# Cached pages in three landing buffers instead of two, and another engine waiting for the last stores

### What is the reference?

```python
def nsa_sample(q, kc, vc, ks, vs, kw, vw, cmpw, cmp_pool, sel_pool, win_buf, page_table):
    ...
    past_cmp = cmp_pool[page_table].reshape((B, past) + cmp_pool.shape[2:])
    kc_full = jnp.concatenate([past_cmp[:, :, 0].astype(kc.dtype), kc], axis=1)
    vc_full = jnp.concatenate([past_cmp[:, :, 1].astype(vc.dtype), vc], axis=1)
    o_cmp, idx, valid = cmp_branch(q, kc_full, vc_full, pos, *cmpw)
    sel_rows = sel_pool.reshape((-1,) + sel_pool.shape[2:])
    ...
    o_sel = sel_attend(q, idx, valid, pos, fetch)
    wb = win_buf.shape[1]
    win_all = jnp.concatenate([win_buf.astype(kw.dtype), jnp.stack([kw, vw], axis=2)], axis=1)
    ...
    o_win, _ = attend(q, win_all[:, :, 0], win_all[:, :, 1], window_mask(pos, kpos))
```

### Which lines change?

The cached rows land in three buffers instead of two; the third is a tile of its own, page_buf, of 1024 floats on each partition. A buffer's selected keys and compressed rows now lie side by side, and each buffer has its own three semaphores. The loads of sequence s wait for the copy of sequence s - 3 instead of s - 2. In layer 0 page 4 is issued at chunk 10 instead of 11, pages 5 and 6 at chunk 11 and page 7 at chunk 12; layer 1 keeps its chunks. ScalarE issues the window keys of three sequences ahead, not of two. At the end SyncE, not GpSimd, waits for the four stores of the result.

```diff
--- before.py
+++ after.py
@@ -75,7 +75,8 @@
 FIRSTS = len(BLOCK_GATES) + OUT_PAIRS + 20 + KD // 2
 DOWN_PARTS = ((0, 8), (8, 8), (16, 6))
 DOWN_CHUNKS = 12
-PAGES_AT = ({8: (2,), 9: (3,), 11: (4, 5), 12: (6, 7)}, {8: (2, 3), 9: (4,), 11: (5, 6), 12: (7,)})
+PAGE_BUFS = 3
+PAGES_AT = ({8: (2,), 9: (3,), 10: (4,), 11: (5, 6), 12: (7,)}, {8: (2, 3), 9: (4,), 11: (5, 6), 12: (7,)})
 GATES_IN_HEADS = (1, 3)
 GLU_IN_HEADS = (5, 7, 9, 11, 13, 15)
 GLU_BEFORE = 2
@@ -174,6 +175,11 @@
 def shared(L, c):
 
     return L + 1 < DEPTH and c >= SHARED_FROM
+
+
+def loads_of(L, s):
+
+    return L * len(range(s % PAGE_BUFS, NB, PAGE_BUFS)) + s // PAGE_BUFS + 1
 
 
 def sums_made(L, c):
@@ -250,6 +256,7 @@
         qpad = sb("qpad", [P, NB * 64 + 64])
         Sf = sb("Sf", [P, 6 * SEQ])
         PT = sb("PT", [P, 2, 2, 2, SEQ])
+        page_buf = sb("page_buf", [P, 1024])
         pcwf = sb("pcw", [P, 8 * UW])
         aT = sb("aT", [P, 4, NT])
         uT = sb("uT", [P, 4, NT])
@@ -367,8 +374,9 @@
         ang = Sf[:, 0:24 * ST].rearrange("p (w k i) -> p w k i", w=3, k=8)
         hg = Sf[:, 0:4 * NSEQ * NCMP].rearrange("p (v n) -> p v n", v=2)
         PTf = PT[:].rearrange("p a b c q -> p (a b c q)")
-        kst = PTf[:, 0:1024].rearrange("p (b v g k) -> p b v g k", b=2, v=2, g=PAGES)
-        cst = PTf[:, 1024:2048].rearrange("p (b x) -> p b x", b=2)
+        page_flat = (PTf[:, 0:1024], PTf[:, 1024:2048], page_buf[:])
+        kst = [x[:, 0:512].rearrange("p (v g k) -> p v g k", v=2, g=PAGES) for x in page_flat]
+        cst = [x[:, 512:1024] for x in page_flat]
         SS = R1[:, 3072:3072 + KEYS]
         PTs = R1[:, 0:7 * P + 32]
         o_rows = R1[:, 960:1216]
@@ -411,10 +419,10 @@
         g_in = sem("g_in")
         smat_in = sem("smat_in")
         h0_in = sem("h0_in")
-        k_in = [sem("k_in0"), sem("k_in1")]
-        kw_in = [sem("kw_in0"), sem("kw_in1")]
+        k_in = [sem(f"k_in{i}") for i in range(PAGE_BUFS)]
+        kw_in = [sem(f"kw_in{i}") for i in range(PAGE_BUFS)]
         v_in = sem("v_in")
-        cmp_in = [sem("cmp_in0"), sem("cmp_in1")]
+        cmp_in = [sem(f"cmp_in{i}") for i in range(PAGE_BUFS)]
         rows_out, cmp_out = sem("rows_out"), sem("cmp_out")
         pe_in = sem("pe_in")
         conv_in = sem("conv_in")
@@ -539,16 +547,16 @@
 
             def pages(L, s):
 
-                if s >= 2:
-                    sp.wait_ge(act_freed, caches_turned(L, s - 2))
+                if s >= PAGE_BUFS:
+                    sp.wait_ge(act_freed, caches_turned(L, s - PAGE_BUFS))
                 elif L > 0:
                     sp.wait_ge(h_done, L * KD + KD)
                 for b in range(PAGES):
                     page = sp.value_load(pt_sb[0:1, s * PAGES + b:s * PAGES + b + 1], min_val=0, max_val=n_pool - 1)
-                    sp.dma_start(kst[:, s % 2, 0, b, :], sel_pool[:, ds(L * n_pool + page, 1), 0, :].rearrange("t a k -> t (a k)")).then_inc(k_in[s % 2], 16)
+                    sp.dma_start(kst[s % PAGE_BUFS][:, 0, b, :], sel_pool[:, ds(L * n_pool + page, 1), 0, :].rearrange("t a k -> t (a k)")).then_inc(k_in[s % PAGE_BUFS], 16)
                     for a in range(2):
-                        sp.dma_start(cst[64 * b:64 * b + 64, s % 2, :].rearrange("p (w a d) -> p w a d", w=4, a=2)[:, :, a, :],
-                                     cmp_pool[:, ds(L * n_pool + page, 1), a, :, :].rearrange("t l w d -> t (l w) d")).then_inc(cmp_in[s % 2], 16)
+                        sp.dma_start(cst[s % PAGE_BUFS][64 * b:64 * b + 64, :].rearrange("p (w a d) -> p w a d", w=4, a=2)[:, :, a, :],
+                                     cmp_pool[:, ds(L * n_pool + page, 1), a, :, :].rearrange("t l w d -> t (l w) d")).then_inc(cmp_in[s % PAGE_BUFS], 16)
 
             for L in range(DEPTH):
                 for m, (name, i) in enumerate(CHUNKS[L]):
@@ -623,6 +631,7 @@
                                          (768, D, dve_freed, V_BASE[DEPTH] + 1)):
                 sp.wait_ge(freed, count)
                 sp.dma_start(y_rows[:, :, c0:c1], xrows[:, 0:2, c0:c1]).then_inc(y_out, 16)
+            sp.wait_ge(y_out, 64)
 
         def dmas_of(name):
             return 2 if name in ("cmp", "w_a", "glu", "up") else 1
@@ -832,7 +841,6 @@
                 await_(cmp_out, DEPTH * 16)
                 await_(states_out, DEPTH * 64)
                 await_(conv_out, DEPTH * 144)
-                pool.wait_ge(y_out, 64)
 
 
         @block.tensor
@@ -955,19 +963,19 @@
 
                     s, what = divmod(j, 2)
                     if what == 0:
-                        pe.wait_ge(k_in[s % 2], L * 2 * 16 * (NB // 2) + 2 * 16 * (s // 2 + 1))
-                        pe.wait_ge(kw_in[s % 2], L * 16 * (NB // 2) + 16 * (s // 2 + 1))
+                        pe.wait_ge(k_in[s % PAGE_BUFS], 2 * 16 * loads_of(L, s))
+                        pe.wait_ge(kw_in[s % PAGE_BUFS], 16 * loads_of(L, s))
                         bank = act_bank()
                         for b in range(2):
                             for g in range(PAGES):
                                 c = (2 * b + g) * P
-                                last = pe.transpose(bank[:, c:c + P], kst[:, s % 2, b, g, :], ident)
+                                last = pe.transpose(bank[:, c:c + P], kst[s % PAGE_BUFS][:, b, g, :], ident)
                         last.then_inc(act_ready, 1)
                     else:
-                        pe.wait_ge(cmp_in[s % 2], L * 4 * 16 * (NB // 2) + 4 * 16 * (s // 2 + 1))
+                        pe.wait_ge(cmp_in[s % PAGE_BUFS], 4 * 16 * loads_of(L, s))
                         bank = act_bank()
                         for c in range(0, 4 * P, P):
-                            last = pe.transpose(bank[:, c:c + P], cst[:, s % 2, c:c + P], ident)
+                            last = pe.transpose(bank[:, c:c + P], cst[s % PAGE_BUFS][:, c:c + P], ident)
                         last.then_inc(act_ready, 1)
 
                 def sum_squares(n):
@@ -1673,13 +1681,13 @@
                 win = A["cache_win"].rearrange("l s (b t) v g d -> t (l s) b v (g d)", b=PAGES)
 
                 def window_keys(s):
-                    act_.dma_start(kst[:, s % 2, 1, :, :], win[:, ds(L * NB + s, 1), :, 0, :]
-                                   .rearrange("t a b k -> t (a b) k")).then_inc(kw_in[s % 2], 16)
+                    act_.dma_start(kst[s % PAGE_BUFS][:, 1, :, :], win[:, ds(L * NB + s, 1), :, 0, :]
+                                   .rearrange("t a b k -> t (a b) k")).then_inc(kw_in[s % PAGE_BUFS], 16)
 
                 if L > 0:
                     act_.wait_ge(h_done, L * KD + KD)
                 if L > 0:
-                    for s in range(2):
+                    for s in range(PAGE_BUFS):
                         window_keys(s)
                 std(L, 0)
                 if L == 0:
@@ -1699,8 +1707,8 @@
                     bank = take(base)
                     if what == 0:
                         fn(keys[:, s, 0:2 * PAST], bank[:]).then_inc(act_freed, 1)
-                        if s + 2 < NB:
-                            window_keys(s + 2)
+                        if s + PAGE_BUFS < NB:
+                            window_keys(s + PAGE_BUFS)
                     else:
                         pairs(bank, s).then_inc(act_freed, 1)
 
@@ -1776,7 +1784,7 @@
                             else:
                                 last = fn(dst, src)
                         last.then_inc(act_freed, 1)
-                    if L == 0 and jobs < 2:
+                    if L == 0 and jobs < PAGE_BUFS:
                         window_keys(jobs)
                     if jobs >= LAG[L]:
                         cache_rows(jobs - LAG[L])
```

### Where does the old version spend its time?

One profiled execution on the slowest core, in us unless ns is written; L12 is line 12 of the kernel. 1 busy time (PEld: TensorE's weight loads), 2 busy tenths in 40 slices (PEclk: granted clock), 3 DMA queues, 4 the chain that ended last, 5 costly groups with the idle time before them and its releaser, 6 DMA issues.

```text
span 1069.9 us, 21424 instructions
## 1 busy us (share of the span) xinstructions
PE 1040.7 (97%) x8275; PEld 924.0 (86%) x8275; DVE 753.7 (70%) x1711; ACT 323.4 (30%) x1021; POOL 236.1 (22%) x384
## 2 busy tenths in 40 slices
PE   8999899999999999999999999999999999999996
PEld 6888787778899999999888778877788999999995
DVE  5999824656788887896644868267487888885673
ACT  5445523450221122111245363255212111110021
POOL 5854410102251111100332534010022111120000
PEclk9999999999999999999999999999999999999999
DMA  9745662523585565444556447426245655544431
GB/s 236 223 120 139 189 204 93 169 90 119 157 192 158 164 170 165 153 154 132 173 145 179 115 135 235 141 76 183 93 144 148 168 158 159 170 162 153 147 123 42
DMA packets 218262, 162.57 MB, mean 152 GB/s; under 512 B 25408, under 2 KB 212254, under 8 KB 218080
## 3 DMA queue, kind: packets, MB, share of 16 engines
q1 hardware_dynamic: 208928, 145.72, 46.4%
q0 software_dynamic: 4480, 13.27, 4.4%
q10 hardware_dynamic: 4752, 2.20, 0.8%
HBM read 157.94 MB, written 7.58 MB: 155 GB/s over the span
## 4 chain that ended last, share of the span: by engine, by line
PE 84%; DVE 10%; issue 2%; ACT 1%; DMA 1%; SPq 1%; DVEq 0%; ACTq 0%
PE bank_dve L874 35%; PE bank_act L874 26%; PE bank_dve L1453 13%; DVE kT L2250 2%; PE bank_dve L1250 1%; PE bank_act L1326 1%; PE bank_o L1341 1%; DVE pcw L2257 1%; DVE Sf L2239 1%; PE bank_o L1293 1%; DVE vpast L2253 1%; DVE vpast L2247 1%; DVE Sf L2254 1%; DVE sg L2483 1%; PE bank_act L1117 1%
## 5 line engine op out<-in xcount | busy, mean ns | idle before, releaser
L874 PE MATMUL bank_act<-xn,ring 128*128 128x264 f32 x720 | 164.8, 387 | 0.9 <-ACT kall L1601 0.9
L874 PEld LDWEIGHTS bank_act<-xn,ring 128*128 128x128 f32 x720 | 135.1, 190 | 26.8 <-issue 4.8
L874 PE MATMUL bank_dve<-sg,vpast 128*128 128x132 f32 x1056 | 129.3, 278 | 0.0
L874 PEld LDWEIGHTS bank_dve<-sg,vpast 128*128 128x128 f32 x1056 | 122.5, 190 | 1.6 <-DVE R L2600 0.4
L874 PE MATMUL bank_dve<-xn,ring 128*128 128x132 f32 (+1 forms) x768 | 97.7, 281 | 0.0
L874 PEld LDWEIGHTS bank_dve<-xn,ring 128*128 128x128 f32 x768 | 92.8, 190 | 1.6
L874 PE MATMUL bank_dve<-sg,ring 128*128 128x132 f32 (+1 forms) x496 | 71.2, 291 | 2.7 <-DVE sg L2483 2.7
L874 PEld LDWEIGHTS bank_dve<-sg,ring 128*128 128x128 f32 x496 | 64.3, 190 | 4.9 <-DVE sg L2483 2.9
L874 PE MATMUL bank_act<-uT,ring 128*128 128x264 f32 x272 | 64.9, 391 | 0.0
L874 PEld LDWEIGHTS bank_act<-uT,ring 128*128 128x128 f32 x272 | 50.4, 190 | 12.3 <-issue 3.0
L874 PE MATMUL bank_act<-ring,xn 128*128 128x256 f32 (+1 forms) x256 | 60.5, 389 | 0.0
(11 more groups left out here) (517 smaller groups left out, 2144.8 us busy)
## 6 DMA issues: line engine op xcount, KB each, us to landing
ring<-in_w_up_dram SPq DMA_DIRECT2D x88, 512.0 KB, 5.1
ring<-in_w_in_dram SPq DMA_DIRECT2D x28, 1024.0 KB, 5.8
ring<-in_w_down_dram SPq DMA_DIRECT2D x16, 1024.0 KB, 5.2
ring<-in_w_glu_dram SPq DMA_DIRECT2D x16, 512.0 KB, 4.3
ring<-in_w_o_dram SPq DMA_DIRECT2D x8, 1024.0 KB, 5.3
ring<-in_w_ple_gate_dram SPq DMA_DIRECT2D x8, 1024.0 KB, 5.2
ring<-in_w_down_dram SPq DMA_DIRECT2D x8, 768.0 KB, 4.4
PT<-in_cache_cmp_dram SPq DMA_DIRECT2D x64, 64.0 KB, 2.5
```

What stands on the lines that cost most here:

```text
L874: ins = pe.matmul(out, lhsT, rhs, start=(k == 0), stop=(k == nk - 1))
```

### How long did it take before?

| | before |
|---|---|
| time, median of 3 runs | 1074.48 us (1071.97 to 1083.49) |
| span of the profiled execution | 1069.9 us |
| TensorE matmul busy | 1040.7 us (97%) |
| VectorE busy | 753.7 us (70%) |
| ScalarE busy | 323.4 us (30%) |
| GpSimd busy | 236.1 us (22%) |
| granted TensorE clock, mean | 0.998 |
| DMA, mean over the span | 152 GB/s |

### What was expected?

The prediction took TensorE, busy 97% of the span, to bound the kernel. From 1074.5 us it took 2.0 us for the page and 0.5 us for the end, giving 1072.0 us, between 1067.5 and 1077.5.

### Faster or slower?

The kernel now needs 0.65% less time.

| | before | after |
|---|---|---|
| time, median (20 runs of each) | 1075.40 us (1071.97 to 1084.19) | 1070.97 us (1065.67 to 1075.25) |
| span of the profiled execution | 1069.9 us | 1064.8 us |
| issue of the last store, in the trace | 1061.71 us | 1062.20 us |
| from there to the end of the span | 8.2 us | 2.6 us |

The ratio of the times is 0.9935, with a 95% interval of 0.9916 to 0.9955: about 7 us, or 0.65%, faster (4.8 to 9.0 us by the interval). The two medians alone lie 4.4 us apart and the two means 6.2: the times of one kernel spread over some 10 us. In the two traces the span shrinks by 5.1 us, and the last two rows of the table say where: the last store goes out half a microsecond later than before, and the end comes 5.6 us sooner behind it.

A forecast was written before the change was run, and what follows sets the result against it.

The forecast's parts named there:

- the end: After the last store: moving the wait for the stores to another engine saves up to 1 us, counted as 0.5 us.
- the page: Layer 0's last page: TensorE's 2.78 us of waiting before its transposes go with three buffers; 2.0 us counted as kept.
- The rival: Around 120 to 140 us: earlier loads delay one weight chunk by 5.8 us, ending about 1077.8 us; over 1% slower: 0.04.
- The third load of window keys in layer 1: ScalarE in layer 1: the extra load costs about 0.5 us ahead of 0.9 us idle, so nothing is lost.

### Why was the prediction right on the time and wrong on where it comes from?

**The main cause.** The kernel became 0.65% faster (ratio 0.9935, interval 0.9916 to 0.9955) above all because GpSimd no longer waits for the result's stores, and its drain, an instruction with which each engine closes the program, no longer stands at the end. The drain takes GpSimd 5.46 us, and the program ends only when every engine has drained. Before the change it ran from 1064.2 to 1069.7 us, behind the landing of the last store, with the other engines idle; after it, from 1035.9 to 1042.5 us, beside TensorE's work. From the issue of the last store to the end of the span it was 8.2 us before and is 2.6 us after. With the wait moved alone, and the pages left in two buffers, the kernel took 0.9961 of the time before (0.9932 to 0.9991), and the same stretch was 2.6 us. With three buffers alone, and GpSimd still waiting for the stores, it took 1.0002 (0.9982 to 1.0022), and the drain stood at the end. With the whole change but GpSimd held until VectorE's last copy, the drain ended the program again, 5.6 us behind the last store.

**The term that failed: the end.** The prediction gave the moved wait "up to 1 us" and counted 0.5 us. In the two traces it was worth 5.58 us, eleven times as much. The prediction took the 8.2 us between the last store and the end for the landing of the stores and a fixed close, and asked only whether another engine would notice the landing sooner. Both engines noticed it about equally fast: GpSimd at 1064.1 us for a store issued at 1061.71, SyncE at about 1064.5 for one issued at 1062.20. What mattered is what the engine has to do after its wait. The trace of the kernel before had the number: the view of the line that closes the program lists five drains, of 1122 ns for TensorE, 730 for VectorE, 235 for ScalarE, 116 for SyncE and 5456 for GpSimd. Those of TensorE and VectorE begin beside the engine's own last work and end 0.04 and 0.05 us behind it; only GpSimd's stands alone. The chain of waits stops at the last work and says nothing of it; a wait of 8.0 us of SyncE for the program's close was the only hint there.

**The term that held: the page.** The prediction said that TensorE's 2.78 us of waiting for page 7 would go and 2.0 us be kept, since the bank of the states' transposes is freed by a ScalarE activation that follows a table load. The trace shows 2.03 us kept, and a new wait of 1.13 us for just that activation; the table load ahead of it takes 1.28 us. (The Trainium skill, page "ScalarE: Activation LUTs", section "What ACT_TABLE_LOAD costs", measures about 1283 ns for the load itself; the trace agrees with its 1.28 us.) With three buffers alone the same stretch gained 2.00 us, and with three buffers and the old chunk table 2.03 us. So the third buffer does this, not the chunks.

**What the prediction did not see: the clock takes such gains back.** The 2.03 us do not arrive at the end of the trace. At 178 us the granted clock fell to 1.2 GHz for 3.4 us, and TensorE lost 1.66 us; it also came to the page 0.82 us later, after waits for the prompt's rows at the start. With three buffers alone the runs showed no gain (ratio 1.0002, 0.9982 to 1.0022): in the trace some 13 us at the lower clock cost more than the 2 us saved, and the mean granted clock of its runs was 0.9912 against 0.9934. Brought to the same clock, by the 1.07 us that the spans of the kernel before grow for each 0.001 of clock, these runs are 2.1 us faster than those before. That the page's 2 us exist is shown in each trace with three buffers. Whether a shift by 2 us puts more of the stretches behind it at the lower clock, or this series merely met more of them, stays open. A fall at 178 to 180 us stands in three of the four traces with three buffers and in neither with two; but over the runs of the kernels in which SyncE waits, the third buffer shows no lower clock, 0.9953 with it (the whole change, 20 runs) and 0.9947 without (10 runs).

**The rival.** The prediction's way to the other side was that loads sent earlier would make the weights late between 120 and 140 us. In the trace after, no wait of TensorE names a weight. The third load of window keys in layer 1 took ScalarE 0.49 us, and the idle time before the square roots went from 0.89 to 0.44 us: hidden, as forecast.

**How 1072.0 us came out near 1070.97.** The range of 1067.5 to 1077.5 us held the time, but the reason was the wrong one: most of the gain came from a term that the prediction counted at a tenth of its size. It also started from a median of three runs (1074.48 us), where twenty gave 1075.40. That the sum still came within about 1 us is luck. The two gains as the traces have them, 5.58 and 2.03 us, taken from 1075.40 would give 1067.8 us. The measured median is 3.2 us above that: in the two traces 2.5 us went to the later start, the clock and small change, which the prediction did not count, and the remaining 0.7 us is small beside the spread of the runs.

### What carries over to other kernels?

Read the end of a trace as a stage of its own: subtract the issue of the last store from the end of the span, and list what each engine does at the line that closes the program. Leave no wait that ends late to the engine with the long close; here GpSimd's cost 5.46 us, and SyncE, which waits in its place, took 7 ns. A gain of 2 us in the middle of a kernel bound by TensorE is judged at the matmuls right behind it, since 3.4 us at the lower clock took back 1.66 of 2.03 us here.

### What did the runs show of the hardware?

- GpSimd's drain took 5.456 us in each of the three traces where GpSimd had long been idle before it (the kernel before, three buffers alone, the late drain), whether or not GpSimd had waited for the stores. In the other three it took 6.618 to 6.630 us, but there it began 1.13 to 1.14 us before GpSimd's last work ended, by the profile's times; it ended 5.49 us behind that work each time. What GpSimd does in these 5.5 us no run here tells.
- The drains of TensorE (1122 ns) and VectorE (730 ns) in the trace of the kernel before are long only because they begin beside the engine's last work: they end 0.04 and 0.05 us behind it.
- The Trainium skill, page "VectorE: DVE Perf Modes", section "The DRAIN you can't avoid", also speaks of drains from the start and the close of a program, of about 12 ns on all five engines. In the trace of the kernel before, the drains at the start took 7 to 10 ns on four engines and 183 ns on GpSimd. At the close SyncE's 7 ns after the change fits too; GpSimd's 5456 ns does not, and here the measurement decides.
- The spread of the times is mostly the clock's: the 27 spans of the kernel before fall into groups by their mean granted clock, from 1069.8 us at 0.998 to 1082.3 us at 0.987.
